# Moving the conv between the projections, and the next chunk's decay stage ahead of the output projection

## The chip, the cores and the metric

The kernel runs on all 8 NeuronCores of one Trainium2 chip, with the same program on each core and no exchange between them. Core *i* takes prompt *i* (2048 tokens) and 16 of the 128 short decode sequences (8 tokens each, so 128 tokens). The metric is device time in microseconds of the slowest core.

The engines are named as in the profile: PE (TensorE) multiplies matrices, DVE (VectorE) and ACT (ScalarE) work elementwise, POOL and SP here only issue DMAs. Each engine runs its own instructions in program order, and waits on semaphores for the others.

## The reference, cut to what matters

One layer: half-step SwiGLU FFN, a mixer, another half-step FFN, a final RMS norm. Only the mixer is touched. Its projections feed two recurrences (SSD and gated linear attention, GLA) whose outputs are normalised, gated, and projected back:

```
def _mixer(h, ...):
    z, xbc, dt, q, k, v, g, gk_lr = _split(h @ w_in, SSD_SPLITS + GLA_SPLITS)
    xpad = jnp.concatenate([conv0, xbc], axis=1)
    conv = conv_b
    for i in range(CONV_W):                       # CONV_W = 4
        conv = conv + xpad[:, i:i + l] * conv_w[i]
    xs, bm, cm = _split(jax.nn.silu(conv), ...)
    dtp = softplus(dt + dt_bias)
    y, ssd_new = _ssd_chunked(xh, dtp, a, bh, ch, ssd0)    # exp of cumulative decays, masked scores, state
    y = _rms((y + d_skip * xh) * silu(z), g_ssd)
    log_a = log_sigmoid(gk_lr @ w_gk2 + b_gk) / 16
    o, gla_new = _gla_chunked(qh, kh, vh, log_a, gla0)
    o = _rms(o, g_gla) * silu(g)
    return concatenate([y, o]) @ w_out, ...
```

## The kernel before, in words

`xT` (the activations, transposed: 1024 features in 8 tiles of 128 partitions, by 2176 tokens) stays in SBUF throughout. FFN1 runs over everything, then the mixer over chunks of 128 tokens, then FFN2 and the final norm. The mixer does the decode tokens (one chunk, `c == NPC`) first, alone, and then the 16 prompt chunks, whose SSD state `ST` and GLA state `SG` pass from chunk to chunk.

A helper class `Prog` records each instruction on its engine's list in the order in which the Python code runs, and puts in the semaphore waits from the overlaps of SBUF regions; a PSUM bank (`ps0` to `ps7`, written `PS[0]` to `PS[7]`) is tracked as a whole, with a read counted as a write. So the order of the Python code is the order of every engine. All instructions of one kind carry the helper's line: 341 matmul, 345 transpose, 362 ACT function, 365, 373, 378 DVE operations, 383 ACT copy, 385 DVE copy.

`chunk_gen` is a Python generator for one chunk. Each `yield` names the stage that has just been recorded:

- **P1**: RMS norm of the chunk (8 squares on ACT, 8 matmuls, `Ln`, `Exp`), `hT` (8 DVE instructions), then 17 projections with features on partitions (`fm_proj`, 8 matmuls of 128 columns each): 8 for the conv input, 4 for `qT`, 4 for `kT`, 1 for `gkT`. They alternate between two banks (`fm_slot`: `PS[0]`, `PS[1]`), and an ACT copy empties each. Then the conv: for each of 8 feature tiles `cc` four DVE instructions (one at line 373, three at 378) into one of two buffers `acc[cc % 2]`, and a `Silu` on ACT into `xc`.
- **P2**: projections with tokens on partitions (24 matmuls of 512 columns into `PS[2]`, `PS[3]`, `PS[4]`, 8 of 256 and 8 of 8 into `PS[5]`), `Silu` of z and g, copies of v and k (`vtok`, `ktok`), the gate matmul into `PS[6]`, then `Exp` and `Ln` for `dtp` and `loga`.
- **S1**: `R` (one DVE product of 1024 columns), decay matmuls into `PS[1]` and `PS[7]`, `Exp` into `decT`, masked scores, transposes, `xdt`, `xdtw`.
- **S2**: SSD output: score and state matmuls into `PS[2]` and `PS[4]`, DVE chain `t1`, norm, first half of `mtok`; then the state `ST`, and its bf16 copy `STb`.
- **S3**: GLA (exponentials of the gates, `qtil`, `ktil`, `attT`, output in `PS[3]`), its norm, second half of `mtok`; `SG`; transposes of `mtok` into `PS[6]`, ACT copy into `mixedT`, output projection (64 matmuls) added to `xT` tile by tile on DVE.

The buffers of P1 and P2 that later stages read exist twice (`setA`, `setB`); those inside S1, S2 and S3 exist once. The loop at the end of `mixer` records, for each chunk c, S1(c), P1(c+1), S2(c), P2(c+1), S3(c).

Of the kernel before, what the change touches and what calls it, by code (L numbers as in the profile page):

```python
# [8 lines left out]
AF = mybir.ActivationFunctionType  # L9
ALU = mybir.AluOpType  # L10
# [3 lines left out]
KC = 8  # L14
# [7 lines left out]
DBG_B = 3  # L22
# [211 lines left out]
def bc(ap, shape):  # L234
    return ap.to_broadcast(list(shape))
# [58 lines left out]
def build(PSEQ=2048, do_ffn1=True, do_mixer=True, do_ffn2=True, dbg=None):  # L294
    NPC = PSEQ // 128
# [39 lines left out]
    with es:  # L335
        S = es.enter_context(nc.sbuf_tensor("S", [128, SBUF_F32], F32))
        PS = [es.enter_context(nc.psum_tensor("ps%d" % i, [128, 512], F32)) for i in range(8)]
        M = Mem(S)

        def mm(out, lhsT, rhs, start=True, stop=True):  # L340
            P.add("pe", lambda e: e.matmul(out, lhsT=lhsT, rhs=rhs, start=start, stop=stop),  # L341
                  reads=[lhsT, rhs], writes=[out])
# [4 lines left out]
        def act(out, in_, func, bias=None, scale=None, accum_out=None, eng="act"):  # L347
            kw = {}
            rd = [in_]
            wr = [out]  # L350
            if bias is not None:
                kw["bias"] = bias
                if not isinstance(bias, float):
                    rd.append(bias)
            if scale is not None:
                kw["scale"] = scale
                if not isinstance(scale, float):
                    rd.append(scale)
            if accum_out is not None:
                kw["accum_out"] = accum_out  # L360
                wr.append(accum_out)
            P.add(eng, lambda e: e.activation(out=out, in_=in_, func=func, **kw), reads=rd, writes=wr)  # L362

        def tt(out, in0, in1, op, eng="dve"):
            P.add(eng, lambda e: e.tensor_tensor(out=out, in0=in0, in1=in1, op=op), reads=[in0, in1], writes=[out])  # L365
# [10 lines left out]
        def stt(out, in0, scalar, in1, op0, op1, eng="dve"):  # L376
            rd = [in0, in1] + ([] if isinstance(scalar, float) else [scalar])
            P.add(eng, lambda e: e.scalar_tensor_tensor(out=out, in0=in0, scalar=scalar, in1=in1, op0=op0, op1=op1),  # L378
                  reads=rd, writes=[out])

        def cp(out, in_, eng="dve"):
            if eng == "act":
                P.add("act", lambda e: e.copy(out=out, in_=in_), reads=[in_], writes=[out])  # L383
            else:
                P.add(eng, lambda e: e.tensor_copy(out=out, in_=in_), reads=[in_], writes=[out])  # L385
# [7 lines left out]
        def dma(q, out, in_, ds):  # L393
            P.add(q, lambda e: e.dma_start(out=out, in_=in_), reads=[in_], writes=[out], dsem=ds)  # L394
# [13 lines left out]
        epsc = cst[:, C_EPS:C_EPS + 1]  # L408
# [115 lines left out]
        def mixer():  # L524
# [17 lines left out]
            ggla_b = pv[:, PV_GGLA:PV_GGLA + 128]  # L542
# [5 lines left out]
            pad = M.f32(KC, 176)  # L548
            acc = [M.f32(128) for _ in range(2)]
            gkT = M.f32(128)  # L550
            mixedT = M.bf16(KC, 128)
# [5 lines left out]
            ssq4 = M.f32(4)  # L557
            rs4 = M.f32(4)
# [11 lines left out]
            t2 = t12[:, 512:1024]  # L570
# [7 lines left out]
            kd = M.bf16(256)  # L578
            attT = xstok.rearrange("p (a b) -> p a b", a=4)
            mtok = M.bf16(1024)  # L580
            decT = mtok
            SG = M.f32(4, 128)
            SGb = M.bf16(4, 128)
            ostage = sc_raw.rearrange("p (q n) -> p q n", q=4)
# [16 lines left out]
            def fm_slot(m):  # L601
                i = fm_i[0] % 2
                fm_i[0] += 1
                return PS[i][0:m, 0:128]

            def chunk_gen(c, bs):
                xc, qT, kT, zs, gs, vtok, ktok, dtp, dtA, loga = bs
                is_s = (c == NPC)
# [6 lines left out]
                padS = pad.rearrange("p k (s t) -> p k s t", s=16)  # L615
# [14 lines left out]
                def fm_proj(col0, m):  # L630
                    ps = fm_slot(m)
                    for kc in range(KC):
                        mm(ps, win[:, kc, col0:col0 + m], hT[:, kc, :], start=(kc == 0), stop=(kc == KC - 1))
                    return ps

                for cc in range(KC):
                    ps = fm_proj(512 + cc * 128, 128)
                    if is_s:
                        cp(padS[:, cc, :, 3:11], ps.rearrange("p (s t) -> p s t", s=16), eng="act")
                    else:  # L640
                        cp(pad[:, cc, 3:131], ps, eng="act")
                for h in range(4 if DBG_B >= 2 else 0):
                    ps = fm_proj(1544 + h * 64, 64)
                    cp(qT[0:64, h, :], ps, eng="act")
                for h in range(4 if DBG_B >= 2 else 0):
                    ps = fm_proj(1800 + h * 64, 64)
                    cp(kT[0:64, h, :], ps, eng="act")
                if DBG_B >= 3:
                    ps = fm_proj(3080, 16)
                    cp(gkT[0:16, :], ps, eng="act")  # L650

                for cc in range(KC):
                    ab_ = acc[cc % 2]
                    for i in range(4):
                        if is_s:
                            src_i = padS[:, cc, :, i:i + 8]
                            dst = ab_.rearrange("p (s t) -> p s t", s=16)
                        else:
                            src_i = pad[:, cc, i:i + 128]
                            dst = ab_  # L660
                        wcol = pv[:, PV_CW + i * 8 + cc: PV_CW + i * 8 + cc + 1]
                        if i == 0:
                            ts(dst, src_i, wcol, pv[:, PV_CB + cc:PV_CB + cc + 1], ALU.mult, ALU.add)
                        else:
                            stt(dst, src_i, wcol, dst, ALU.mult, ALU.add)
                    act(xc[:, cc, :], ab_, AF.Silu)
                if not is_s:
                    cp(pad[:, :, 0:3], pad[:, :, 128:131])

# [63 lines left out]
                else:  # L733
# [17 lines left out]
                    for s_ in range(16):  # L751
                        b = s_ % 2
# [66 lines left out]
                else:  # L819
# [13 lines left out]
                    for s_ in range(16):  # L833
                        b = s_ % 2
# [12 lines left out]
                    for h in range(4):  # L847
                        mm(PS[3][:, h * 128:(h + 1) * 128], attT[:, h, :], vtok[:, h * 128:(h + 1) * 128], start=True, stop=False)
                        mm(PS[3][:, h * 128:(h + 1) * 128], ostT[:, h * 128:(h + 1) * 128], ident, start=False, stop=True)
                for h in range(4):  # L850
                    act(t2[:, h * 128:(h + 1) * 128], PS[3][:, h * 128:(h + 1) * 128], AF.Square, accum_out=ssq4[:, h:h + 1])
                act(rs4, ssq4, AF.Ln, bias=epsc, scale=1.0 / 128.0)
                act(rs4, rs4, AF.Exp, scale=-0.5)
                tt(gs.rearrange("p (h v) -> p h v", h=4), gs.rearrange("p (h v) -> p h v", h=4),
                   bc(ggla_b.unsqueeze(1), [128, 4, 128]), ALU.mult)
                for h in range(4):
                    stt(mtok[:, 512 + h * 128:512 + (h + 1) * 128], PS[3][:, h * 128:(h + 1) * 128], rs4[:, h:h + 1],
                        gs[:, h * 128:(h + 1) * 128], ALU.mult, ALU.mult)
                if not is_s:
                    for h in range(4):  # L860
                        mm(PS[7][0:64, h * 128:(h + 1) * 128], kd[:, h * 64:(h + 1) * 64], vtok[:, h * 128:(h + 1) * 128])
                    for h in range(4):
                        stt(SG[0:64, h, :], SG[0:64, h, :], eq[0:64, h, 127:128], PS[7][0:64, h * 128:(h + 1) * 128], ALU.mult, ALU.add)
                    cp(SGb[0:64].rearrange("p a b -> p (a b)"), SG[0:64].rearrange("p a b -> p (a b)"), eng="act")
                    if last_p:
                        gsem = P.dsem()
                        store_sems.append(gsem)
                        dma("sp", ogla_p_d.rearrange("h d v -> d h v"), SG[0:64], gsem)

                if last_p or is_s:  # L870
                    tm_proj(PS[1][:, 0:512], 512, 512)
# [26 lines left out]
            if not DBG_SKIP_SAMPLE:  # L898
                run_all(chunk_gen(NPC, setA))
# [6 lines left out]
            memset(pad, 0.0)  # L906
            sets = [setA, setB]
            gens = [chunk_gen(c, sets[c % 2]) for c in range(NPC)]
            assert next(gens[0]) == 'P1'
            assert next(gens[0]) == 'P2'  # L910
            for c in range(NPC):
                nxt = gens[c + 1] if c + 1 < NPC else None
                assert next(gens[c]) == 'S1'
                if nxt is not None:
                    assert next(nxt) == 'P1'
                assert next(gens[c]) == 'S2'
                if nxt is not None:
                    assert next(nxt) == 'P2'
                assert next(gens[c]) == 'S3'
            M.reset(mk)  # L920

        if do_mixer:
            mixer()
# [12 lines left out]
        for t0 in range(0, NT, TG):  # L936
            n = min(TG, NT - t0)
            rms_rstd(t0, n, sq, rstd, PS[6][:, 0:n])
            for kc in range(KC):
                b = i % 4  # L940
# [93 lines left out]
```

How the kernel before makes its waits and increments, by code:

```python
    def emit_engine(self, e_name, e, esem):  # L167
        for op in self.ops[e_name]:
            for (key, seq) in op.waits:
                if isinstance(key, DSem):
                    e.wait_ge(key.h, seq)
                else:
                    p = self.ops[key][seq - 1]
                    c = p.cnt
                    e.wait_ge(esem[key][(c - 1) // EPOCH], (c - 1) % EPOCH + 1)
            if op.fn is None:
                continue
            ins = op.fn(e)
            if op.dsem is not None:
                ins.then_inc(op.dsem.h, 16)
            elif op.signal:
                c = op.cnt
                ins.then_inc(esem[e_name][(c - 1) // EPOCH], 1)
```

## Time and profile before

| | |
|---|---|
| median of 3 runs | 2574.15 us (2573.62 to 2576.56) |
| the profiled execution | 2575.53 us; span of its slowest core 2574.0 us |
| spans of the 8 cores | 2559.5 to 2574.0 us, granted clock 0.818 to 0.824 |
| PE busy | 1787.0 us, 69% |
| DVE busy | 1024.2 us, 40% |
| ACT busy | 663.4 us, 26%; 69 table loads of 1283 ns, 88.5 us |
| DMA in the prompt chunks | 0 to 1 GB/s, against 30 GB/s over the span |
| chain that ended last | PE 61%, DVE 15%, ACT 9%, issue 7%, DMA 6% |

The page divides the span into 40 slices of 64 us. PE is busy for nine tenths or more of each slice in the two FFNs, and for five or six tenths in the prompt chunks (slices 15 to 30, about 920 to 1990 us). There DVE is at four tenths and ACT at three.
### The profile page before, as it was taken

Reading aid. Unit: us, or ns where it says so; the run is one execution under the profiler, and the core shown is the slowest. Engines: PE = TensorE matmul, PEld = TensorE weight load, DVE = VectorE, ACT = ScalarE, POOL = GpSimd, SP = SyncE. Lnnn points to the kernel's source line nnn. Section 1 sums busy time; section 2 is a strip of 40 time slices with the busy share of each in tenths; the row PEclk is TensorE's granted clock in tenths of the full one; section 3 lists DMA queues with packets and bytes.
Section 4 is the critical chain, followed back from the end, with each engine's and each line's share of the span. In section 5 each row is a group of like instructions: output and inputs, shape, how many; then the busy total and the mean of one; then the engine's idle time right before and its main releaser. Section 6 shows DMA issues by size and latency. Waiting matters only on the chain.

```text
span 2574.0 us, 32583 instructions; the slowest of 8 cores (2559.5 to 2574.0 us)
## 1 busy us (share of the span) xinstructions
PE 1787.0 (69%) x11114; PEld 959.2 (37%) x11114; DVE 1024.2 (40%) x2266; ACT 663.4 (26%) x1660; POOL 31.7 (1%) x43
## 2 busy tenths in 40 slices
PE   2899999993321455566555555556556899999995
PEld 0344444442211233434333343333333244444442
DVE  2533333332222344444444444444444533233335
ACT  3111111112110133343333333443343311111114
POOL 0000000000000000000000000000000000000000
PEclk9999999996555577777767777777776899999997
DMA  9323140016221100000000000000002331221003
GB/s 212 47 43 42 21 62 1 1 24 116 63 66 37 30 1 1 1 1 1 1 1 1 1 1 1 1 1 1 1 1 34 60 62 21 42 42 21 1 1 139
DMA packets 62742, 77.33 MB, mean 30 GB/s; under 512 B 2563, under 2 KB 49427, under 8 KB 61558
## 3 DMA queue, kind: packets, MB, share of 16 engines
q0 software_dynamic: 28784, 43.04, 11.1%
q1 hardware_dynamic: 33798, 32.21, 4.1%
q8 instruction: 94, 1.54, 0.2%
q14 instruction: 66, 0.54, 0.1%
HBM read 102.48 MB, written 15.81 MB: 46 GB/s over the span
## 4 chain that ended last, share of the span: by engine, by line
PE 61%; DVE 15%; ACT 9%; issue 7%; DMA 6%; SPq 1%; DVEq 1%; ACTq 0%; POOL 0%; POOLq 0%
PE ps L341 60%; DVE S L378 8%; DVE S L365 6%; ACT S L362 5%; ACT S L383 2%; ACT L362 2%; DMA S<-st_ssd 2%; DMA S<-st_gla 2%; DVE S L373 1%; DMA S<-xT 1%; DMA S<-wi 1%; PE ps L345 1%; SPq L394 1%; DVEq L175 1%; DMA yT<-S 0%
## 5 line engine op out<-in xcount | busy, mean ns | idle before, releaser
L341 PE MATMUL ps<-S 128*128 128x512 bf16 (+8 forms) x10796 | 1735.0, 316 | 678.0 <-DVE S L365 341.5
L341 PEld LDWEIGHTS ps<-S 128*128 128x128 bf16 (+4 forms) x10796 | 926.3, 110 | 1487.2 <-issue 987.6
L362 ACT ACTIVATE S<-ps 128x512 f32<-128x512 f32 (+6 forms) x426 | 200.0, 484 | 1111.4 <-PE ps L341 1103.3
L365 DVE TENSOR_TENSOR S<-S,ps 128x512 bf16<-128x512 f32 (+3 forms) x405 | 206.7, 510 | 646.3 <-PE ps L341 640.6
L378 DVE SCALAR_TENSOR_TENSOR S<-S 128x128 f32<-128x128 f32 (+5 forms) x715 | 279.5, 417 | 206.4 <-ACT S L362 157.8
L378 DVE SCALAR_TENSOR_TENSOR S<-ps,S 128x512 f32<-128x512 f32 (+2 forms) x468 | 259.0, 571 | 193.5 <-PE ps L341 134.8
L362 ACT ACTIVATE S<-S 128x128 bf16<-128x128 f32 (+7 forms) x595 | 201.8, 363 | 292.4 <-DVE S L378 150.7
L365 DVE TENSOR_TENSOR S<-S 128x512 f32<-128x512 f32 (+6 forms) x238 | 153.6, 663 | 62.0 <-DMA S<-st_ssd 53.6
L383 ACT COPY S<-ps 128x128 f32<-128x128 f32 (+6 forms) x355 | 112.5, 324 | 185.9 <-PE ps L341 178.3
L345 PE MATMUL ps<-S 128*128 128x128 bf16 (+2 forms) x318 | 56.4, 297 | 99.5 <-DMA S<-st_ssd 68.1
L373 DVE TENSOR_SCALAR S<-S 128x128 f32<-128x128 f32 x136 | 46.5, 342 | 186.3 <-ACT S L362 144.2
L362 ACT ACT_TABLE_LOAD x69 | 88.5, 1283 | 18.7 <-DMA S<-xT 13.4
L345 PEld LDWEIGHTS ps<-S 128*128 128x128 bf16 (+2 forms) x318 | 33.6, 136 | 117.9 <-issue 117.2
L383 ACT CAST S<-S 64x512 bf16<-64x512 f32 (+1 forms) x48 | 29.6, 617 | 169.2 <-DMA S<-st_gla 89.3
L365 DVE TENSOR_TENSOR S<-ps,S 128x256 f32<-128x256 f32 (+3 forms) x85 | 40.3, 476 | 76.2 <-PE ps L341 72.8
L378 DVE SCALAR_TENSOR_TENSOR S<-S,ps 64x128 f32<-64x128 f32 x128 | 35.6, 332 | 80.7 <-PE ps L341 80.7
L383 ACT CAST S<-ps 128x512 bf16<-128x512 f32 x33 | 19.4, 589 | 99.7 <-PE ps L345 99.7
L370 DVE TENSOR_SCALAR S<-S 128x256 bf16<-128x256 bf16 (+2 forms) x50 | 14.1, 281 | 41.5 <-ACT S L362 41.5
L394 POOL DMA_DIRECT2D S<-w2i x10 | 8.9, 893 | 1672.4 <-PE ps L341 1636.6
L385 DVE COPY S<-ps 128x256 f32<-128x256 f32 x17 | 7.2, 424 | 47.9 <-PE ps L341 47.9
L362 ACT ACTIVATE S<-ps,S 128x128 f32<-128x128 f32 (+1 forms) x32 | 15.6, 487 | 27.4 <-PE ps L341 17.5
L362 ACT ACTIVATION_READ_ACCUMULATOR S<-ps 128x1 f32 x68 | 14.1, 207 | 0.0
(13 smaller groups left out, 36.9 us busy)
## 6 DMA issues: line engine op xcount, KB each, us to landing
S<-w1i POOLq DMA_DIRECT2D x8, 1280.0 KB, 12.9
S<-w2i POOLq DMA_DIRECT2D x8, 1280.0 KB, 11.2
S<-xT SPq DMA_DIRECT2D x8, 1088.0 KB, 22.4
yT<-S SPq DMA_DIRECT2D x32, 256.0 KB, 2.2
S<-wi POOLq DMA_DIRECT2D x8, 774.0 KB, 19.2
S<-w1o POOLq DMA_DIRECT2D x4, 1280.0 KB, 12.6
S<-w2o POOLq DMA_DIRECT2D x4, 1280.0 KB, 10.2
S<-st_ssd SPq DMA_DIRECT2D x16, 256.0 KB, 3.0
```

Of the source, the lines that this page charges most:

```text
L175: e.wait_ge(esem[key][(c - 1) // EPOCH], (c - 1) % EPOCH + 1)
L341: P.add("pe", lambda e: e.matmul(out, lhsT=lhsT, rhs=rhs, start=start, stop=stop), reads=[lhsT, rhs], writes=[out])
L345: P.add("pe", lambda e: e.transpose(out, in_, ident), reads=[in_, ident], writes=[out])
L362: P.add(eng, lambda e: e.activation(out=out, in_=in_, func=func, **kw), reads=rd, writes=wr)
L365: P.add(eng, lambda e: e.tensor_tensor(out=out, in0=in0, in1=in1, op=op), reads=[in0, in1], writes=[out])
L370: P.add(eng, lambda e: e.tensor_scalar(out=out, in0=in0, scalar1=s1, scalar2=None, op0=op0), reads=rd, writes=[out])
L373: P.add(eng, lambda e: e.tensor_scalar(out=out, in0=in0, scalar1=s1, scalar2=s2, op0=op0, op1=op1), reads=rd, writes=[out])
L378: P.add(eng, lambda e: e.scalar_tensor_tensor(out=out, in0=in0, scalar=scalar, in1=in1, op0=op0, op1=op1), reads=rd, writes=[out])
L383: P.add("act", lambda e: e.copy(out=out, in_=in_), reads=[in_], writes=[out])
L385: P.add(eng, lambda e: e.tensor_copy(out=out, in_=in_), reads=[in_], writes=[out])
L394: P.add(q, lambda e: e.dma_start(out=out, in_=in_), reads=[in_], writes=[out], dsem=ds)
```

## The change

There are three edits. The conv of tile `cc - 1` is recorded right after the projection and copy of tile `cc`, in place of after all 17 projections; the last one stands after the first `qT` copy. S3 is cut in two: `S3a` ends with the GLA state, and the GLA norm, the transposes and the output projection follow in `S3`. And the loop records P1(c+1), P2(c+1), S2(c), S3a(c), S1(c+1), S3(c). So that S1(c+1) may write `decT` while `mtok` of chunk c is still needed, `decT` now shares the memory of `mixedT`.

```diff
-            decT = mtok
+            decT = mixedT.rearrange("p a b -> p (a b)")
...
-                for cc in range(KC):
+                def conv_cc(cc):
                     ab_ = acc[cc % 2]
...
+                for cc in range(KC):
+                    ps = fm_proj(512 + cc * 128, 128)
...
+                    if cc >= 1:
+                        conv_cc(cc - 1)
+                for h in range(4):
+                    ps = fm_proj(1544 + h * 64, 64)
+                    cp(qT[0:64, h, :], ps, eng="act")
+                    if h == 0:
+                        conv_cc(KC - 1)
...
                         dma("sp", ogla_p_d.rearrange("h d v -> d h v"), SG[0:64], gsem)
+                yield 'S3a'
+                for h in range(4):
+                    act(t2[:, h * 128:(h + 1) * 128], PS[3][:, h * 128:(h + 1) * 128], AF.Square, accum_out=ssq4[:, h:h + 1])
...
+            step(0, 'P1')
+            step(0, 'P2')
+            step(0, 'S1')
             for c in range(NPC):
...
+                if c + 1 < NPC:
+                    step(c + 1, 'P1')
+                    step(c + 1, 'P2')
+                step(c, 'S2')
+                step(c, 'S3a')
+                if c + 1 < NPC:
+                    step(c + 1, 'S1')
+                step(c, 'S3')
```

The first place is ACT in stage P1 of a middle chunk. Before, from the last copies of the conv input to the conv's `Silu` (the 128x128 ACTIVATE rows out of SBUF):

```order
L383 COPY S<-ps0 128x128
L383 COPY S<-ps1 64x128
L383 COPY S<-ps0 64x128
L383 COPY S<-ps1 64x128
L383 COPY S<-ps0 64x128
L383 COPY S<-ps1 64x128
L383 COPY S<-ps0 64x128
L383 COPY S<-ps1 64x128
L383 COPY S<-ps0 64x128
L383 COPY S<-ps1 16x128
L362 ACTIVATE S<-S 128x128 x8
```

And now, from the copy of conv tile 6 on:

```order
L383 COPY S<-ps0 128x128
L362 ACTIVATE S<-S 128x128
L383 COPY S<-ps1 128x128
L362 ACTIVATE S<-S 128x128
L383 COPY S<-ps0 64x128
L362 ACTIVATE S<-S 128x128
L383 COPY S<-ps1 64x128
L383 COPY S<-ps0 64x128
L383 COPY S<-ps1 64x128
L383 COPY S<-ps0 64x128
```

Seven of the eight `Silu` now stand in front of the second `qT` copy and the eighth right before it; none stands behind the `gkT` copy.

The second place is PE between the last matmuls of P1 (16x128) and the GLA ones (64x128 into `ps6`). Before:

```order
L341 MATMUL ps1<-S 16x128 x8
L341 MATMUL ps2<-S 128x64 x8
L341 MATMUL ps4<-S 128x256 x4
L341 MATMUL ps2<-S 128x512 x8
L341 MATMUL ps3<-S 128x512 x8
L341 MATMUL ps4<-S 128x512 x8
L341 MATMUL ps5<-S 128x256 x8
L341 MATMUL ps5<-S 128x8 x8
L341 MATMUL ps6<-S 128x256
L341 MATMUL ps6<-S 64x128 x4
```

And now:

```order
L341 MATMUL ps1<-S 16x128 x8
L341 MATMUL ps2<-S 128x512 x8
L341 MATMUL ps3<-S 128x512 x8
L341 MATMUL ps4<-S 128x512 x8
L341 MATMUL ps5<-S 128x256 x8
L341 MATMUL ps5<-S 128x8 x8
L341 MATMUL ps6<-S 128x256
L341 MATMUL ps2<-S 128x64 x8
L341 MATMUL ps4<-S 128x256 x4
L341 MATMUL ps6<-S 64x128 x4
```

The SSD output matmuls (64 and 256 columns, `ps2` and `ps4`) moved behind the whole of P2.

The third place is DVE from the end of the conv (the 128x8x3 copy) to the SSD state. Before:

```order
L385 COPY S<-S 128x8x3
L365 TENSOR_TENSOR S<-ps4,S 128x512
L365 TENSOR_TENSOR S<-S,ps2 128x512
L365 TENSOR_TENSOR S<-S 128x512 x3
L378 SCALAR_TENSOR_TENSOR S<-S 128x256 x2
L365 TENSOR_TENSOR S<-S 128x512
L365 TENSOR_TENSOR S<-S,ps4 128x512
L385 COPY S<-ps5 128x256
L365 TENSOR_TENSOR S<-ps5,S 128x8
```

And now:

```order
L385 COPY S<-S 128x8x3
L385 COPY S<-ps5 128x256
L365 TENSOR_TENSOR S<-ps5,S 128x8
L365 TENSOR_TENSOR S<-ps6,S 128x256
L370 TENSOR_SCALAR S<-S 128x256
L365 TENSOR_TENSOR S<-S 128x8
L365 TENSOR_TENSOR S<-ps4,S 128x512
L365 TENSOR_TENSOR S<-S,ps2 128x512
L365 TENSOR_TENSOR S<-S 128x512 x3
```

The five P2 instructions, the first of which is the `ktok` copy out of `ps5` and the last `dtA`, moved ahead of the SSD chain.

## Rows read from the trace of the kernel before

**Rows 1.** Timeline, DVE, first convolution instruction of chunks 1 and 15: start, duration, instruction [idle].
```profile
937.73 0.35 DVE L373 TENSOR_SCALAR S<-S 128x128 f32<-128x128 f32 x1 [0.87 <-ACT S L383]
...
1892.78 0.34 DVE L373 TENSOR_SCALAR S<-S 128x128 f32<-128x128 f32 x1 [0.88 <-ACT S L383]
```

**Rows 2.** Timeline, stage P1 of one middle chunk.
```profile
1344.38 13.19 PE L341 MATMUL ps<-S 128*128 128x128 bf16 x146 [1.58 <-DVE S L378]
...
1346.46 0.27 ACT L383 COPY S<-ps 128x128 f32<-128x128 f32 x1 [2.79 <-PE ps L341]
...
1346.83 0.35 DVE L373 TENSOR_SCALAR S<-S 128x128 f32<-128x128 f32 x1 [0.87 <-ACT S L383]
...
1347.31 0.27 ACT L383 COPY S<-ps 128x128 f32<-128x128 f32 x1 [0.59 <-PE ps L341]
...
1359.08 0.35 DVE L373 TENSOR_SCALAR S<-S 128x128 f32<-128x128 f32 x1 [8.91 <-ACT S L362]
...
1360.89 0.31 ACT L362 ACTIVATE S<-S 128x128 bf16<-128x128 f32 x1 [1.72 <-DVE S L378]
...
1368.90 0.68 DVE L365 TENSOR_TENSOR S<-ps,S 128x512 f32<-128x512 f32 x1
```

**Rows 3.** Timeline, stages S2 and P2 of the same iteration.
```profile
1373.65 1.28 ACT L362 ACT_TABLE_LOAD   x1
...
1378.12 3.57 PE L341 MATMUL ps<-S 128*128 128x512 bf16 x26 [1.62 <-DVE S L365]
...
1381.17 0.42 DVE L385 COPY S<-ps 128x256 f32<-128x256 f32 x1 [3.19 <-PE ps L341]
...
1384.27 1.32 ACT L362 ACTIVATE S<-ps 64x512 f32<-64x512 f32 x3
...
1384.68 0.16 DVE L365 TENSOR_TENSOR S<-S 128x8 f32<-128x8 f32 x1
```

**Rows 4.** Timeline, stage S3 and then S1 and P1 that follow.
```profile
1387.82 1.94 PE L341 MATMUL ps<-S 128*128 128x128 bf16 x12 [1.05 <-DVE S L365]
...
1391.30 1.13 DVE L378 SCALAR_TENSOR_TENSOR S<-ps,S 128x128 bf16<-128x128 f32 x4 [3.13 <-ACT S L362]
...
1391.79 1.04 PE L345 MATMUL ps<-S 128*128 128x128 bf16 x4 [1.49 <-DVE S L378]
...
1394.06 1.00 ACT L383 COPY S<-ps 128x1024 bf16<-128x1024 bf16 x1
...
1401.41 1.22 DVE L365 TENSOR_TENSOR S<-S 128x1024 f32<-128x1024 f32 x1
...
1402.77 2.65 PE L341 MATMUL ps<-S 128*128 128x512 f32 x12 [1.68 <-DVE S L365]
...
1407.06 0.49 PE L341 MATMUL ps<-S 128*128 128x128 bf16 x2 [1.30 <-ACT S L362]
...
1414.28 0.35 DVE L373 TENSOR_SCALAR S<-S 128x128 f32<-128x128 f32 x1 [1.23 <-ACT S L383]
```

**Rows 5.** Timeline, stage S1 one iteration earlier.
```profile
1333.94 4.33 PE L341 MATMUL ps<-S 128*128 128x512 f32 x12 [1.68 <-DVE S L365]
...
1338.91 2.69 DVE L365 TENSOR_TENSOR S<-S 128x512 bf16<-128x512 bf16 x4
```

**Rows 6.** Windows: busy time by engine, granted clock (PEclk), DMA.
```profile
1350.00:1352.00 2.00, 1.99 (x23) 1.84 (x22) 0.17 (x1) 0.67 (x3) 0.00 (x0) 0.64 0.00 0
...
2455.00:2475.00 20.00, 20.00 (x94) 8.83 (x94) 6.21 (x9) 2.39 (x4) 0.00 (x0) 1.00 0.00 1
...
2540.00:2550.00 10.00, 6.03 (x12) 1.15 (x11) 7.21 (x11) 7.15 (x14) 0.00 (x0) 0.50 0.77 286
```

**Rows 7.** Timeline, DVE, chunk 0 before the loop.
```profile
896.36 0.35 DVE L373 TENSOR_SCALAR S<-S 128x128 f32<-128x128 f32 x1 [0.93 <-ACT S L383]
...
923.55 1.22 DVE L365 TENSOR_TENSOR S<-S 128x1024 f32<-128x1024 f32 x1 [0.17 <-DVE S L365]
```

**Rows 8.** Timeline, ACT, stage S3 of the last chunk.
```profile
1967.48 1.54 ACT L362 ACTIVATE S<-ps 64x512 f32<-64x512 f32 x3 [1.32 <-PE ps L341]
```

More of the change, by code:

```diff
@@ L634, in fm_proj @@
                     return ps
-                for cc in range(KC):
[L637 to L652, printed above, removed]
+                def conv_cc(cc):
                     ab_ = acc[cc % 2]
@@ L666, in chunk_gen @@
                     act(xc[:, cc, :], ab_, AF.Silu)
+                for cc in range(KC):
+                    ps = fm_proj(512 + cc * 128, 128)
+                    if is_s:
+                        cp(padS[:, cc, :, 3:11], ps.rearrange("p (s t) -> p s t", s=16), eng="act")
+                    else:
+                        cp(pad[:, cc, 3:131], ps, eng="act")
+                    if cc >= 1:
[6 more added lines that the diff above has]
+                for h in range(4):
+                    ps = fm_proj(1800 + h * 64, 64)
+                    cp(kT[0:64, h, :], ps, eng="act")
+                ps = fm_proj(3080, 16)
+                cp(gkT[0:16, :], ps, eng="act")
                 if not is_s:
@@ L849, in chunk_gen @@
                         mm(PS[3][:, h * 128:(h + 1) * 128], ostT[:, h * 128:(h + 1) * 128], ident, start=False, stop=True)
[L850 to L858, printed above, removed]
                 if not is_s:
@@ L868, in chunk_gen @@
                         dma("sp", ogla_p_d.rearrange("h d v -> d h v"), SG[0:64], gsem)
+                yield 'S3a'
+                for h in range(4):
+                    act(t2[:, h * 128:(h + 1) * 128], PS[3][:, h * 128:(h + 1) * 128], AF.Square, accum_out=ssq4[:, h:h + 1])
+                act(rs4, ssq4, AF.Ln, bias=epsc, scale=1.0 / 128.0)
+                act(rs4, rs4, AF.Exp, scale=-0.5)
+                tt(gs.rearrange("p (h v) -> p h v", h=4), gs.rearrange("p (h v) -> p h v", h=4),
+                   bc(ggla_b.unsqueeze(1), [128, 4, 128]), ALU.mult)
+                for h in range(4):
+                    stt(mtok[:, 512 + h * 128:512 + (h + 1) * 128], PS[3][:, h * 128:(h + 1) * 128], rs4[:, h:h + 1],
+                        gs[:, h * 128:(h + 1) * 128], ALU.mult, ALU.mult)
                 if last_p or is_s:
@@ L908, in mixer, with step @@
             gens = [chunk_gen(c, sets[c % 2]) for c in range(NPC)]
-            assert next(gens[0]) == 'P1'
-            assert next(gens[0]) == 'P2'
-            for c in range(NPC):
[L912 to L919, printed above, removed]
+            def step(c, name):
+                got = next(gens[c])
+                assert got == name, (got, name)
+            step(0, 'P1')
+            step(0, 'P2')
+            step(0, 'S1')
+            for c in range(NPC):
+                if c + 1 < NPC:
[6 more added lines that the diff above has]
+                step(c, 'S3')
             M.reset(mk)
```

## The prediction

> **What bounds the kernel now.** I read the page's chain of waits first, then the timeline of two iterations, then short windows for the clock. From the first conv instruction of chunk 1 to that of chunk 15 the loop takes 1892.78 - 937.73 = 955.05 us for 14 iterations, 68.2 us each [rows 1]. No engine is the bound: the timeline shows one serial chain that crosses PE, DVE and ACT again and again. What matters is how much of each stage stands alone on that chain. I call T the start of the first conv instruction of P1, and E the start of the first exponential of the GLA stage, and cut the loop at these two.
>
> T to E before, for one chunk, is 1346.83 to 1384.27, 37.4 us [rows 2, 3]. Its pieces: DVE runs two tiles of the conv and then idles 8.9 us, because the third tile needs the buffer which the first `Silu` reads, and that `Silu` is queued on ACT behind all 17 projection copies. The conv ends 22 us after T. PE has finished P1 long before, and the first 16 of P2's large matmuls run under the SSD chain on DVE, which takes 1368.90 to 1378.12, 9.2 us. Then the third bank of P2, `ktok` at 1381.17, and the gates [rows 3]. E to T of the next chunk takes the rest, 68.2 - 37.4 = 30.8 us.
>
> **The change, T to E.** *The conv.* One tile takes DVE (1368.90 - 1359.08)/6 = 1.63 us (the small copy at its end included), and a `Silu` starts 1.8 us after its tile and takes 0.3 [rows 2]. With the `Silu` between the copies DVE has no wait for them: 8 tiles take 13.0 us, so that the conv ends 8.9 us earlier. One thing is lost: the load of the `Silu` table (1.28 us, as in rows 3) now comes between tile 0 and the copy of tile 2, and delays tile 2 by about 0.5. The last `Silu` ends at T + 0.5 + 7 x 1.63 + 1.8 + 0.3 = 14.0.
>
> *What is late next.* The same edit ties PE to DVE. Two banks serve all 17 projections, and the second `qT` copy stands behind the last `Silu`. It ends at about T + 14.3, and only then may PE start the fourth `qT` projection. Behind it stand 6 projections (one `qT`, four `kT`, `gkT`) and then all of P2. At the lower level a projection takes 1347.31 - 1346.46 = 0.85 us [rows 2]. I take the lower level: while it is paced, PE has 0.85 us of work in each 1.63, and in the final norm, with two matmuls of 512 columns after each pair of squares, a stretch with PE busy for 6.03 of 10 us stayed at 0.50 [rows 6]. 6 x 0.85 = 5.1, so P1 ends on PE at T + 19.5. In the trace the clock rose 7 us after a dense start at 1344.38 [rows 2, 6]; I take about 5 us as the middle here, since PE is not idle before, so that P2 runs at 2.4 GHz.
>
> *P2.* PE's first group there, 24 matmuls of 512 columns, of which 8 were in the 3.05 us from 1378.12 to `ktok` [rows 3]. The other 16 add 16 x 20.00/94 = 3.4 [rows 6]. `ktok` starts at T + 19.5 + 3.05 + 3.4 = T + 25.9. In the trace before it was T + 34.3. So far the change is 8.4 us ahead.
>
> *The SSD chain.* It is now behind P2 on DVE: behind `ktok`, the two sums, the scaling of `loga` and `dtA`, which wait for ACT's load, `Exp` and `Ln`. `dtA` ended 1384.84 - 1381.17 = 3.7 us after `ktok` started [rows 3]: T + 29.6. All PE matmuls that the chain needs are done by then. The chain took 9.2 us with one table load of 1.28 on it; now the table is already that of `Exp` and `Ln`, so 7.9: T + 37.5. Then ACT's `STb` copy (0.6) and E at T + 38.1. That is 0.7 later than before: the 8.4 are given back by the chain that used to be under P2's matmuls and is now in series with them, while DVE idles some 12 us between the end of the conv and `ktok`.
>
> Of the four loads in an iteration (69 in the whole program) two go, since P1's and P2's `Silu` now follow each other; one was on the path and is counted. The Trainium skill, ScalarE: Activation LUTs, What ACT_TABLE_LOAD costs, gives 1283 ns for the load and another 1380 ns for the drain with it. The trace agrees with the first, and its load at 1373.65 begins where ACT is waiting anyway, so that it shows no drain of this size. By the page's figure the sum would be about 14 x 1.4 = 19 us lower, still slower than before.
>
> **E to T.** *S3a.* PE's 12 matmuls start at E + 3.55 [rows 3, 4]. PE has been nearly idle since P2, some 14 us, so I take the lower level: 1.3 + 0.2 for the `ktil` ones before them, and the `SG` update starts at E + 5.2, takes 1.1, and `R` starts at E + 6.35. *S1.* At the lower level the decay matmuls, 1.35 us after `R`, take 4.33, and S1's DVE work ends at 1338.91 + 2.69, 9.0 us after `R` [rows 5]: E + 15.35. *S3.* The GLA squares on ACT follow its S1 work and are covered by DVE's S1 work. The gate product 0.6, then from the first scaling product to the end of the transposes 1392.83 - 1391.30 = 1.5 and 0.15 to the copy [rows 4]: `mixedT` starts at E + 17.6. From it to the last sum into `xT` it was 1401.41 - 1394.06 = 7.35: E + 24.95. The first norm matmul shares `PS[0]` with the last output tile, so it waits for that sum, 0.15; from it to T it was 1414.28 - 1407.06 = 7.2. E to T is 32.3, against 30.8. The split of S3 hides the wait of the GLA norm, but S1 now stands with the clock at its lower level each time; before it was there in about half of the iterations (4.33 and 2.65 us, [rows 4, 5]).
>
> **The sum.** An iteration takes 38.1 + 32.3 = 70.4 us against 68.2: +2.2, and over 14 of them +31. The decode chunk and chunk 0 have nothing to interleave with: from T to `R` chunk 0 took 27.2 us [rows 7], and takes now 25.9 + 3.7 = 29.6; with +3.0 for the decode chunk together +5.5. The last T to E costs +0.7. In the last chunk E came at 1967.48, 74.7 us after the last T, so about 74.7 - 37.4 = 37.3 after the E before it [rows 1, 8]; now the chain starts when the output projection is over, 24.95 + 7.9, and to E it is longer in this chunk, which transposes its state for the store: an estimate of 3 us, together 35.9, so -1.4. Total 31 + 5.5 + 0.7 - 1.4 = +36 us. The profiled execution took 2575.53 us, so 2611.5; it lies 1.4 above the median of the runs, and on the scale of the median the forecast is 2610.
>
> **The rivals.**
>
> *A: the clock comes up (faster).* If the paced projections count as activity, the tail of P1 runs at 2.4 GHz: a projection takes half of 0.85 and some 0.1 of issue, 0.55, so 1.8 us less; and if S1's decay matmuls come at that level, 4.33 becomes 2.65, 1.7 less. An iteration takes 66.9: 14 x -1.3 = -18, the first two chunks +2, the rest -2: 2556. For it: the clock before changed twice or more in an iteration, and PE's work of P1 and P2 is now one piece. Against it: rows 6. It decides from 2.2 us of gain per iteration on, which takes both parts.
>
> *B: the changes cancel.* One of the two parts comes true, or the page's drain: 0.4 to 0.8 us per iteration are left, and the time is 2574 to 2590.
>
> *C: the clock stays low into P2 (slower still).* If P2's large matmuls run at 1.2 GHz, 24 x 0.21 = 5.1 us are added to an iteration, and the time is 2610 + 14 x 5.1 = 2681. For it: the clock has to rise between T + 14.5 and P2. Against it: it rose within 7 us of a dense start, which is T + 21.5 at the latest, so that only about a fifth of this is likely: 2610 + 15.
>
> *D: the change does not remove the wait.* It does on ACT's order; the 8.9 us idle of DVE before the third tile has no other cause in the trace. This has no chance of its own.
>
> **How the numbers follow.** The forecast case (2590 to 2640) has 0.50, C beyond it 0.10, B 0.17, and A 0.23. A measurement of this kernel tells about 0.2% from no change, 5 us. B falls into 0.09 within that and 0.08 above it. So faster 0.24, same 0.09, slower 0.67. The range runs from A's time, 2556, to 2645, where the forecast with C's likely share and 1.5 us more per iteration would end; alone, the likeliest case has 2590 to 2640.
>
> **What would show it.** In the profile after, the idle time of the conv's first instruction (line 373) for ACT's `Silu` is gone, and there are about 37 table loads. DVE idles 11 to 13 us before the `ktok` copy, waiting for PE. `ktok` comes 26 us after T, and E 38; at 24.3 A's first part is right. The decay matmuls take 4.3 us in most iterations. PE's granted clock over the loop stays at about 0.7. An iteration of less than 68.2 us, or a DVE chain that starts before the end of P2, would make the prediction wrong.

## The result, and the profile after

The changed kernel takes 2631.58 us (median), against 2576.34 us for the kernel before in the same comparison: ratio 1.0218, 95% interval 1.0207 to 1.0229. It is slower by 2.2%. The forecast was 2610 us with a range of 2556 to 2645. Ratios leave out executions in which one die ran slower than the other, and so a ratio can differ from that of two medians.

The profiled execution took 2630.49 us, 55 us more than that of before. The first conv instruction of chunk 1 stands at 942.45 us in it, and 14 iterations take 71.6 us each, in place of 68.2 [rows 1]: 14 x 3.41 = 47.7 of the 55 us. Of the rest 4.7 (942.45 against 937.73) lie in the decode chunk and chunk 0, and 2.5 behind the last T.

The groups of instructions of the page after (line, engine, operation, shapes, count | busy us, mean ns | idle time of the engine just before them, and what ended it) show what moved:

```profile
L385 DVE COPY S<-ps 128x256 f32<-128x256 f32 x17 | 7.2, 425 | 207.1 <-PE ps L341 207.1
L373 DVE TENSOR_SCALAR S<-S 128x128 f32<-128x128 f32 x136 | 46.5, 342 | 47.5 <-ACT S L383 47.5
L362 ACT ACT_TABLE_LOAD x39 | 50.0, 1283 | 51.7 <-DVE S L378 18.2
```

The conv's first instructions (L373) no longer wait for ACT's `Silu` (8.9 us each time in [rows 2]), and 30 of the 69 table loads are gone (39 are left). In their place DVE waits 207 us, 12.2 each time, before the `ktok` copy (L385), for PE.

One iteration of the timeline after (start, duration, instruction [idle before]). First P1 and P2:

```profile
1371.83 0.34 DVE L373 TENSOR_SCALAR S<-S 128x128 f32<-128x128 f32 x1 [0.87 <-ACT S L383]
...
1373.62 1.28 ACT L362 ACT_TABLE_LOAD   x1 [1.04 <-DVE S L378]
...
1379.51 1.01 PE L341 MATMUL ps<-S 128*128 128x128 bf16 x8 [0.61 <-ACT S L383]
...
1385.40 0.31 ACT L362 ACTIVATE S<-S 128x128 bf16<-128x128 f32 x1 [1.16 <-DVE S L378]
1385.62 0.40 ACT L383 COPY S<-ps 64x128 f32<-64x128 f32 x2
1386.00 12.77 PE L341 MATMUL ps<-S 128*64 128x128 bf16 x100 [0.59 <-ACT S L383]
...
1397.69 0.42 DVE L385 COPY S<-ps 128x256 f32<-128x256 f32 x1 [12.30 <-PE ps L341]
...
1401.28 0.68 DVE L365 TENSOR_TENSOR S<-ps,S 128x512 f32<-128x512 f32 x1
```

The last `Silu` starts at T + 13.6 (T is 1371.83, as in the forecast the first conv instruction), the copies behind it release PE at 1386.00, T + 14.2, and from there PE works without a break through the tail of P1 and all of P2. `ktok` comes at T + 25.9 and the SSD chain at T + 29.45. Then S3a, S1 and S3, from E, the first GLA exponential, on:

```profile
1409.74 1.33 ACT L362 ACTIVATE S<-ps 64x512 f32<-64x512 f32 x3
...
1413.40 2.36 PE L341 MATMUL ps<-S 128*128 128x128 bf16 x12 [0.94 <-DVE S L365]
1415.87 1.11 DVE L378 SCALAR_TENSOR_TENSOR S<-S,ps 64x128 f32<-64x128 f32 x4 [2.62 <-PE ps L341]
1416.91 1.21 DVE L365 TENSOR_TENSOR S<-S 128x1024 f32<-128x1024 f32 x1
...
1418.27 4.33 PE L341 MATMUL ps<-S 128*128 128x512 f32 x12 [2.50 <-DVE S L365]
...
1423.31 3.29 DVE L365 TENSOR_TENSOR S<-S 128x512 bf16<-128x512 bf16 x5 [0.17 <-DVE S L365]
...
1428.38 1.01 ACT L383 COPY S<-ps 128x1024 bf16<-128x1024 bf16 x1 [2.77 <-PE ps L345]
...
1436.66 0.34 PE L341 MATMUL ps<-S 128*128 128x128 bf16 x2 [0.65 <-DVE S L365]
...
1443.81 0.35 DVE L373 TENSOR_SCALAR S<-S 128x128 f32<-128x128 f32 x1 [1.23 <-ACT S L383]
```

E is at T + 37.9, and the next T at E + 34.1. These rows answer to [rows 3 to 5]. The windows after, for the 12 GLA matmuls, the first part of the decay matmuls and the first half of the output projection (the value behind the five counts in brackets is the granted clock: 0.50 in these three):

```profile
1413.40:1415.80 2.40, 2.36 (x12) 1.19 (x12) 0.00 (x0) 0.00 (x0) 0.00 (x0) 0.50 0.00 0
1418.20:1420.40 2.20, 2.13 (x3) 1.13 (x4) 0.00 (x0) 0.00 (x0) 0.00 (x0) 0.50 0.00 0
...
1429.50:1432.50 3.00, 2.96 (x29) 2.99 (x30) 0.71 (x3) 0.30 (x2) 0.00 (x0) 0.50 0.00 0
1432.50:1436.00 3.50, 3.50 (x38) 3.34 (x36) 1.30 (x5) 0.00 (x0) 0.00 (x0) 0.60 0.00 0
```

The last row is the rest of the output projection, at 0.60 on average. Over the 14 iterations the mean granted clock is 0.64; it was 0.74 before.

### The profile page after: what moved, and what is told of

It is laid out like the page before. It is cut to its first block, busy times and chain, and to the rows that moved or that the text cites. A ratio compares the mean times of both kernels' runs of the same rounds, so it can differ in the third digit from the quotient of the medians.

```text
span 2628.9 us, 32562 instructions; the slowest of 8 cores (2624.5 to 2628.9 us)
## 1 busy us (share of the span) xinstructions
PE 1857.7 (71%) x11114; PEld 1031.8 (39%) x11114; DVE 1025.9 (39%) x2266; ACT 611.5 (23%) x1630; POOL 31.7 (1%) x43
## 4 chain that ended last, share of the span: by engine, by line
PE 59%; DVE 17%; issue 8%; ACT 8%; DMA 6%; SPq 1%; DVEq 1%; ACTq 0%; POOL 0%; POOLq 0%
PE ps L341 58%; DVE S L378 8%; DVE S L365 7%; ACT S L362 5%; ACT S L383 2%; DMA S<-st_ssd 2%; DVE S L373 2%; PE ps L345 2%; DMA S<-st_gla 2%; DMA S<-xT 1%; DMA S<-wi 1%; ACT L362 1%; SPq L394 1%; DMA yT<-S 1%; DVEq L175 1%
## 5 line engine op out<-in xcount | busy, mean ns | idle before, releaser
L341 PE MATMUL ps<-S 128*128 128x512 bf16 (+9 forms) x10796 | 1808.4, 328 | 624.9 <-DVE S L365 224.2
L341 PEld LDWEIGHTS ps<-S 128*128 128x128 bf16 (+4 forms) x10796 | 1000.9, 119 | 1434.2 <-issue 916.9
L345 PE MATMUL ps<-S 128*128 128x128 bf16 (+2 forms) x318 | 52.6, 278 | 136.5 <-DMA S<-st_ssd 68.8
L385 DVE COPY S<-ps 128x256 f32<-128x256 f32 x17 | 7.2, 425 | 207.1 <-PE ps L341 207.1
L373 DVE TENSOR_SCALAR S<-S 128x128 f32<-128x128 f32 x136 | 46.5, 342 | 47.5 <-ACT S L383 47.5
L362 ACT ACTIVATE S<-ps,S 128x128 f32<-128x128 f32 (+1 forms) x32 | 15.6, 487 | 29.4 <-PE ps L341 15.7
```

The costliest lines, as they stand in the source:

```text
L345: P.add("pe", lambda e: e.transpose(out, in_, ident), reads=[in_, ident], writes=[out])
L373: P.add(eng, lambda e: e.tensor_scalar(out=out, in0=in0, scalar1=s1, scalar2=s2, op0=op0, op1=op1), reads=rd, writes=[out])
```

## The experiments

The table gives, for each kernel, the ratio to the kernel before in its own comparison, and three means that I took from the start times in its trace: an iteration from T to T over 14 chunks, T to E, and E to the next T. They are of the core with the longest span; for the kernel with two `Silu` late they are of core 0.

| kernel | ratio (95% interval) | iteration | T to E | E to T |
|---|---|---|---|---|
| before | 1 | 68.2 | 37.1 | 31.1 |
| changed | 1.0218 (1.0207 to 1.0229) | 71.6 | 37.9 | 33.7 |
| interleaving alone | 0.9999 (0.9987 to 1.0012) | 67.9 | 36.8 | 31.1 |
| loop order alone | 1.0012 (0.9974 to 1.0051) | 68.7 | 35.0 | 33.7 |
| changed, two `Silu` late | 1.0031 (1.0019 to 1.0044) | 68.8 | 35.3 | 33.5 |
| changed, one fill | 1.0187 (1.0162 to 1.0211) | 70.6 | 37.6 | 33.1 |
| changed, three fills | 1.0099 (1.0076 to 1.0122) | 69.5 | 37.5 | 32.1 |
| 8 accumulators, old loop | 0.9433 (0.9414 to 0.9453) | 59.3 | 28.5 | 30.8 |
| the same, `SG` first | 0.9521 (0.9498 to 0.9544) | 60.4 | 28.5 | 31.9 |
| 8 accumulators, new loop | 0.9572 (0.9553 to 0.9590) | 61.7 | 28.2 | 33.5 |
| 8 accumulators, S1 last | 0.9405 (0.9386 to 0.9423) | 58.9 | 28.0 | 30.9 |

### The two halves of the change, each alone

The kernel before with the interleaved conv (`conv_cc` as in the diff), in the old loop:

```diff
-                for cc in range(KC):            # conv, after all 17 projections
+                def conv_cc(cc): ...
+                    if cc >= 1:
+                        conv_cc(cc - 1)         # after projection cc
```

> The conv stands between the projections as in the changed kernel, but the loop keeps the old order (S1, P1, S2, P2, S3 with S3 whole) and decT its old memory. My theory, PE is tied to the conv: PE ends P1 only 19.5 us after the first conv instruction T, in place of 9 to 10, and the SSD matmuls of S2 stand behind it, so that the SSD chain on DVE starts about 20.5 us after T against 22.1 before. An iteration becomes 1.6 us shorter, the program about 24 us: 2550 us, ratio 0.990. Rival, the interleaving is good by itself and the loss is the loop order's alone: all of the 8.9 us wait is gained, ratio 0.95 to 0.96. Second rival, the low clock in the paced projections costs more than is gained: ratio above 1.00.

And the changed kernel with the conv back behind the projections:

```diff
-                    if cc >= 1:
-                        conv_cc(cc - 1)
+                for cc in range(KC):            # conv, after all 17 projections
```

> The loop order, the cut of S3 and decT are those of the changed kernel, but the conv stands after all 17 projections as before, with its two buffers. My theory: the conv again ends 22 us after T, P2's matmuls are over by then, the SSD chain starts behind the gates at T + 27 and takes 7.9 us, E (the first GLA exponential) comes at T + 35.6 (before: 37.1), and E to T takes 33.7 as in the changed kernel (before: 31.1), so an iteration is about 1.1 us longer: 2591 us, ratio 1.006. Rival, the loop order costs the whole of the loss: ratio 1.02. Rival, it gains and the interleaving loses: ratio below 1.00.

Neither moves the time by what its interval can tell, 0.9999 and 1.0012, and together they cost 2.2%. (The iterations of the second are 0.4 us longer than before, about 6 us of the program, which lies within its interval.) In the old loop the interleaving gives 0.3 us an iteration, in the new one it costs 71.6 - 68.7 = 2.9. The loop order alone came out nearly as computed: T to E 35.0 where 35.6 was expected, E to T 33.7, and the ratio just under the expected 1.006. In it the gain in T to E (2.1 us) pays for most of the loss in E to T (2.6); with the interleaving on top, T to E is 37.9 and that gain is gone. The interleaving alone fell short of its 1.6 us. Its timeline:

```profile
1350.19 0.35 DVE L373 TENSOR_SCALAR S<-S 128x128 f32<-128x128 f32 x1 [0.87 <-ACT S L383]
...
1369.84 0.69 DVE L365 TENSOR_TENSOR S<-ps,S 128x512 f32<-128x512 f32 x1 [6.07 <-PE ps L341]
...
1371.68 3.40 PE L341 MATMUL ps<-S 128*128 128x512 bf16 x15 [0.63 <-DVE S L365]
...
1379.07 4.97 PE L341 MATMUL ps<-S 128*128 128x512 bf16 x26 [3.99 <-DVE S L365]
...
1383.52 0.42 DVE L385 COPY S<-ps 128x256 f32<-128x256 f32 x1 [4.60 <-PE ps L341]
```

The SSD chain starts at T + 19.65, 2.4 us earlier than before, since it waits for PE and no longer for the conv. But now the first large matmuls of P2 find the clock up (3.40 us for 15), PE is through with them sooner and idles 4 us, and the last group's 26 matmuls, which took 3.57 us before at a granted clock of 1.00 [rows 3], take 4.97 at 0.71. `ktok` follows their start by 4.45 us in place of 3.05. On average over the 14 iterations the chain starts 2.1 us earlier, and `ktok` follows that group's start 1.8 us later than before: most of the gain goes there.

### Is P2 late because of the last `Silu`?

```diff
-                    act(xc[:, cc, :], ab_, AF.Silu)
+                    if cc < KC - 2:
+                        act(xc[:, cc, :], ab_, AF.Silu)
...
                 cp(gkT[0:16, :], ps, eng="act")
+                for cc in range(KC - 2, KC):
+                    act(xc[:, cc, :], acc[cc % 2], AF.Silu)
```

> The changed kernel, with the Silu of the last two conv tiles recorded on ACT behind the gkT copy; the conv on DVE stands where it stood. My theory, that P2 comes late because the second qT copy waits on ACT for the last Silu: this copy now follows the Silu of tile 5, 3.2 us earlier, and with it the 6 projections, P2, ktok (22.7 us after T in place of 25.9) and the iteration: 2631 - 17 x 3.2 = 2577, ratio to before 1.000. Rival, P2 is late for another reason (PE's own work at the lower clock): no change, ratio 1.022.

`ktok` came at T + 23.3 on average, and an iteration became 2.8 us shorter: ratio 1.0031, from 1.0218. Two ACT instructions of 0.3 us each in another place took back about five sixths of the loss, nearly all of it in T to E. The wait is the one the forecast named. It is not the whole of the loss against before: E to T is still 33.5 us here, against 31.1.

### The wait removed without tying PE

The kernel before, with eight accumulators. They lie in `eq` and `ek`, which no stage uses between P1's start and S3; `M.f32(256)` keeps all other addresses.

```diff
-            acc = [M.f32(128) for _ in range(2)]
+            M.f32(256)
...
+            acc = [eq[:, i, :] for i in range(4)] + [ek[:, i, :] for i in range(4)]
...
-                    ab_ = acc[cc % 2]
+                    ab_ = acc[cc]
```

> The kernel before with one thing changed: the conv has eight accumulators in place of two (they lie in eq and ek, which are free then), so that DVE does not wait for a Silu, while the projections and their copies stay in front of the Silu on ACT. My theory: the conv ends 13.1 us after T in place of 22, PE is through P1 at T + 10 as before, and the SSD chain starts at once: nearly the whole wait of 8.9 us is gained, 14 or 15 times, and in the decode chunk and chunk 0 only a part. 2575 - 125 = 2450 us, ratio 0.95. Rival, the wait was hidden behind P1 and P2 on PE and the next wait takes over: ratio 0.98 to 1.00.

Then the same accumulators and conv position in the changed kernel's loop:

> The changed kernel's loop and cut of S3, with the conv after the projections and eight accumulators. Against the run with the old loop and eight accumulators it shows the price of the loop order once the conv wait is gone. My theory: P2 on PE stands in series in front of the SSD chain: PE ends P1 at T + 10, ktok starts at about T + 16.5, E at T + 28.7 (old loop with eight accumulators: 28.3), E to T is 33.7 against 31.1, an iteration is about 3 us longer: 2450 + 45 = 2495 us, ratio 0.968. Rival, the new order is the better one as soon as PE is free of the conv: below the time of the old loop.

The first takes 2431.77 us against 2581.07: ratio 0.9433. The conv ends 13.1 us after T, and an iteration is 8.9 us shorter than before, the whole wait. So the wait was on the path and could be had in full; what the change lost came from how it removed the wait. In the new loop the same conv gives 0.9572, 2.4 us more an iteration: 2.7 more in E to T, 0.3 less in T to E.

### Which half of the new loop costs

Eight accumulators, P2 still ahead of S2, but S3 whole and S1 last:

```diff
             for c in range(NPC):
                 if c + 1 < NPC:
                     step(c + 1, 'P1')
                     step(c + 1, 'P2')
                 step(c, 'S2')
-                step(c, 'S3a')
-                if c + 1 < NPC:
-                    step(c + 1, 'S1')
                 step(c, 'S3')
+                if c + 1 < NPC:
+                    step(c + 1, 'S1')
```

> Eight accumulators, the conv after the projections, and a loop of P1(c+1), P2(c+1), S2(c), S3(c) whole as before, S1(c+1) last: P2 still stands ahead of the SSD chain, as in the changed kernel, but S1 no longer stands inside S3. It tells apart the two halves of the new order, whose sum was 61.7 against 59.3 us per iteration with eight accumulators. My theory: the loss is the place of S1 (E to T 33.5 against 30.8 us), because S1's DVE products, which used to run beside the squares of the next norm, stand in front of the scaling of the GLA output; P2 ahead of S2 costs nothing (T to E 28.2 against 28.5). So an iteration takes 28.2 + 30.9 = 59.1 us, 2430 us in all, ratio 0.943. Rival, the loss lies in having PE's clock low after P2, wherever S1 stands: 61 to 62 us, ratio 0.955 to 0.957.

Ratio 0.9405, 2423.37 us, the fastest kernel here: T to E 28.0, E to T 30.9. Its S1:

```profile
1327.38 1.22 DVE L365 TENSOR_TENSOR S<-S 128x1024 f32<-128x1024 f32 x1
1328.74 2.65 PE L341 MATMUL ps<-S 128*128 128x512 f32 x12 [1.68 <-DVE S L365]
...
1332.03 2.69 DVE L365 TENSOR_TENSOR S<-S 128x512 bf16<-128x512 bf16 x4
1333.04 0.41 PE L341 MATMUL ps<-S 128*128 128x128 bf16 x2 [1.31 <-ACT S L362]
```

Right behind the output projection the decay matmuls find the clock up in most iterations (2.65 us for 4.33), and S1's DVE products run beside the squares and matmuls of the next norm, which begin at 1333.04. In the changed kernel these products (3.29 us at 1423.31, the gate product with them) stand in front of the GLA scaling and of everything after it. So S1 inside S3 costs 2.6 us in E to T, in two parts that no run separates. In the four iterations of this kernel whose decay matmuls take 4.33 us, E to T is 32.2 to 32.5; in the other ten it is 30.1 to 30.6. Read so, some 1.5 of the 2.6 us go with the clock and 1.1 with the place of the DVE products. P2 ahead of S2 costs nothing once PE is free of the conv (T to E 28.0 and 28.2, against 28.5).

The one piece of the cut that fits the old loop, the `SG` update ahead of the GLA norm:

```diff
+                if not is_s:
+                    ...                         # kd matmuls, SG update, SGb copy
                 for h in range(4):
                     act(t2[:, ...], PS[3][:, ...], AF.Square, accum_out=ssq4[:, h:h + 1])
...
-                if not is_s:
-                    ...
```

> The old loop with eight accumulators, and in S3 the GLA state update stands ahead of the GLA norm (the one piece of the cut of S3 that the old loop can take). My theory: the copy of mtok's transposes no longer waits on ACT for the SGb copy, which waited for the state update on DVE (the copy started at 1394.06 while the transposes ended at 1392.83): about 1.1 us less per iteration, 16 us in all, ratio lower by 0.006 than that of the run without it. Rival, the wait is only moved onto the norm on DVE: no difference.

It went against both: 0.9521 against 0.9433, E to T longer by 1.1 us. The timeline says why:

```profile
1331.69 1.12 DVE L378 SCALAR_TENSOR_TENSOR S<-S,ps 64x128 f32<-64x128 f32 x4 [2.73 <-PE ps L341]
...
1332.95 0.62 ACT L383 CAST S<-S 64x512 bf16<-64x512 f32 x1 [5.96 <-DVE S L378]
1333.48 0.27 ACT L362 ACTIVATE S<-ps 128x128 f32<-128x128 f32 x1
```

The `SGb` copy stands ahead of the four squares on ACT now, and waits 5.96 us for the update; the squares, whose input was there before, wait with it. I had looked at who waits behind the copy in the old place, and not in the new one.

### The clock

The changed kernel with matmuls that nobody reads, to hold PE's clock up in S3a and S1:

```diff
                 act(esuf, PS[0][:, 0:256], AF.Exp)
+                if not is_s:
+                    for _ in range(16):
+                        mm(PS[1][:, 0:512], identb, win[:, 0, 0:512])
```

> The changed kernel with 16 more matmuls of 128x512 per prompt chunk, into bank ps1, which nothing reads before it is written anew; they stand between the gate matmuls of the GLA stage and its first attention matmuls, where PE idled 6.1 us. They add work and change no result. My theory, that E to T is 33.7 us and not the forecast 32.3 because PE's matmuls there (S3a, decay, output projection) all run at the lower clock: with the clock held up an iteration is 2 to 3 us shorter, 2631 becomes 2590 to 2600, ratio to before 1.006 to 1.010. Rival, the time there is latency between engines and not clock: 2631 or more, ratio 1.022 or more.

With this one fill the decay matmuls still came at the lower clock (4.26 us at best), and the gain was 0.3%, less than expected: the ratios' intervals touch, but an iteration is 1.0 us shorter. So two more were added, 4 before the mask product and 9 ahead of the decay matmuls:

> The changed kernel with three fills of PE per prompt chunk (matmuls of 128x512 into bank ps1 that nothing reads): 16 before the first GLA attention matmuls as in the run with one fill, 4 more before the mask product, and 9 between the kd matmuls and the decay matmuls. They add work and change no result. In the run with one fill the clock was up for S3a's first matmuls and down again for the decay matmuls (4.26 us). If the lower clock there is the 1.4 us that my forecast missed, the decay matmuls now take 2.7 us and E to T falls from 33.1 (one fill) to 31 or 32, the time to about 2600, ratio 1.009. Rival, the fills themselves delay the matmuls behind them by as much as the clock gives: ratio 1.019 or more.

Ratio 1.0099, as expected: E to T 32.1 us, an iteration 2.1 us shorter than in the changed kernel, although PE executes 29 matmuls more in it. Its windows over the GLA matmuls with the second fill, and over the third fill with the decay matmuls:

```profile
1399.60:1404.00 4.40, 4.40 (x21) 1.90 (x19) 2.22 (x6) 0.62 (x1) 0.00 (x0) 0.68 0.00 0
1404.00:1407.70 3.70, 3.70 (x20) 2.15 (x19) 0.30 (x1) 1.16 (x2) 0.00 (x0) 0.92 0.00 0
```

So the fills take back about three fifths of what E to T lost against the old loop (33.7 to 32.1, of 33.7 to 31.1). They don't raise the clock each time: in nine of the 14 iterations E to T is 31.1 to 31.8, in the other five 33.3 to 33.5.

The first two fills in the fastest version:

> The fastest version so far (eight accumulators, the conv after the projections, P2 ahead of S2, S3 whole, S1 last) with two fills of PE per prompt chunk that change no result: 16 matmuls of 128x512 before the first GLA attention matmuls and 4 before the mask product. If the lower clock in S3 is still worth something here, S3's 12 matmuls take 2.0 or less in place of 2.37 us and the output projection rises earlier: 0.5 to 1.5 us less of E to T, 2400 to 2415 us, ratio 0.935 to 0.939. Rival, the fills delay what stands behind them on PE by as much: ratio 0.940 or more.

Slower, 0.9484 (0.9465 to 0.9503) against 0.9405. The rival held; which instruction the fills delay there was not followed up.

## Why the prediction was right, and where it was short

**The side and the mechanism.** The forecast was slower by 36 us; it was 55. The step on which it rested, that the eight microseconds gained by the conv are given back because P2 now stands in series with the SSD chain behind a PE tied to ACT, is shown by three runs: two `Silu` elsewhere take back 2.8 us an iteration, eight accumulators without interleaving 9.9 (new loop), and loop order or interleaving alone cost next to nothing. But T to E is the smaller part of the loss: of the 3.4 us an iteration, 0.8 lie there and 2.6 in E to T, where the forecast had 0.7 and 1.5.

**T to E.** Forecast 38.1, mean 37.9; `ktok` at T + 25.9 forecast and measured; DVE's idle time before it 12 and 12.3. The delay by the table load was 0.4 for 0.5. The lower clock in the paced projections, for which I took the rate of [rows 2] because of the final norm in [rows 6], was there from 1377.8 on (1.01 us for 8 matmuls at 1379.51). Just before, from 1374.0 to 1376.6, it was up, and 16 matmuls took 1.05 us; that changed nothing, because PE waits for ACT there.

**E to T.** Forecast 32.3, measured 33.7 on average: this is the step that was mis-sized, in two terms. The 12 GLA matmuls I priced at 0.107 us each, like the projections. They took 2.36 us, 0.20 each. In the row before [rows 4] they already took 1.94 with the clock up for part of it (0.80 on average); the row was there, and I worked from another row's rate. The second is the path from the `mixedT` copy to the first norm matmul, 1436.66 - 1428.38 = 8.3 us where I took 7.35 + 0.15 from one chunk. The output projection ran at the lower clock for most of its 64 matmuls, as the window shows. I had taken the lower level for S3a and for the decay matmuls, and for the projection a row in which the clock had risen halfway. The first made `R` come at E + 7.2 in place of 6.35. Together 0.8 + 0.8 = 1.6 of the 1.8 us that are missing in the iteration shown, where E to T is 34.1.

The trace before would have given both. Its iterations alternate: in seven the decay matmuls take 2.65 us and E to T is 29.6 to 30.0, in the other seven they take 4.33 or more and E to T is 32.2 to 32.8. [rows 4] is from the first kind. In the second the 12 GLA matmuls took 2.4 us and the copy to `R` 7.9 in place of 7.35, one iteration earlier for instance:

```profile
1318.05 2.37 PE L341 MATMUL ps<-S 128*128 128x128 bf16 x12 [1.06 <-DVE S L365]
```

The forecast took the decay matmuls from the second kind and the copy to `R` from the first, and for the GLA matmuls it took neither.

**The rest.** 14 iterations of +3.4 in place of +2.2 are 17 of the missing 19 us. The first two chunks cost 4.7 us for a forecast of 5.5. From the last T to the end it is 2.5 us more, where the forecast had 0.7 less; that was not followed up. From T to `R` the forecast gave chunk 0 29.6 us; it took 29.2, and the decode chunk 644.25 - 614.89 = 29.4:

```profile
614.89 0.35 DVE L373 TENSOR_SCALAR S<-S 128x128 f32<-128x128 f32 x1 [27.98 <-ACT S L383]
...
644.25 1.22 DVE L365 TENSOR_TENSOR S<-S 128x1024 f32<-128x1024 f32 x1 [0.17 <-DVE S L365]
```

**The signs.** DVE idled 12.2 us before `ktok` (forecast 11 to 13), the decay matmuls took 4.3 us on average (4.3), and there were 39 table loads (about 37). One sign was wrong: PE's granted clock over the loop was to stay at about 0.7, and it fell from 0.74 to 0.64.

**The rivals.** A (the clock comes up) did not happen by itself. Its second part, forced with fills in S3a and S1 and net of what the fills cost, is worth 2.1 us an iteration; the sign would have turned from 2.2 on by the forecast's sum, and from 3.4 on by what was measured. Its first part (the tail of P1 at 2.4 GHz) occurred in no iteration (`ktok` never came before T + 25.7) and was not forced. C (the clock low into P2) did not happen: after 1386.00 the clock was low while P1's tail ran and up for P2's large matmuls:

```profile
1386.00:1390.00 4.00, 4.00 (x38) 4.00 (x39) 0.00 (x0) 1.05 (x5) 0.00 (x0) 0.50 0.01 4
1390.00:1392.00 2.00, 2.00 (x17) 1.30 (x15) 0.00 (x0) 0.51 (x2) 0.00 (x0) 0.76 0.00 0
1392.00:1397.60 5.60, 5.60 (x38) 3.07 (x36) 0.00 (x0) 1.78 (x3) 0.00 (x0) 1.00 0.00 0
```

The drain that the Trainium skill (ScalarE: Activation LUTs, What ACT_TABLE_LOAD costs) gives with each table load is not seen here: T to E moved as the 1.28 us of the load alone say, and in the kernel before a load starts at 1378.74 as the cast ahead of it ends, and the `Silu` behind it starts 1.30 us later. The chances of the cases add up to 0.23 for faster and 0.68 for slower, not to the 0.24 and 0.67 given. One thing that I did not weigh at all: that the two halves of the change might each be neutral.

## What to carry to other kernels

When an engine waits for a buffer, first count what one more buffer costs: here unused memory gave the whole wait, 5.7%, while moving the consumer forward put its waits in front of PE's bank copies, gained nothing in the old loop and lost 2.9 us an iteration in the new one. Moving code on an in-order engine moves every wait in it: look at what stands behind each wait in the new place (the second `qT` copy, the GLA squares), not only at what stood behind it in the old one. And two moves that each measure as nothing can cost 2% together, so each part of a reordering is worth a run of its own, and the combination too.

## What the runs showed of the hardware that I had not expected

Work that nobody reads can pay: 29 more matmuls of 512 columns in each iteration made the changed kernel 1.2% faster, and useful matmuls behind them ran at a mean granted clock of 0.92 in the stretch shown (the decay matmuls had 0.50 to 0.71 in the changed kernel). It did not carry over: 20 such matmuls made the fastest version 0.8% slower. The 8 GLA matmuls into one bank, whose stationary operands alternate between 128 and 64 rows, took 1.80 us at the lower clock, 0.22 each, twice the 0.107 per 128 columns of the projections; that the alternation is the cause was not tested:

```profile
1413.40 1.80 PE L341 MATMUL ps<-S 128*128 128x128 bf16 x8 [0.94 <-DVE S L365]
```
